# Five stages of a one-layer decoder step rebuilt: opening, first branch, output norm, router and end

### What does this kernel compute?

```
xn     = rmsnorm(x, norm1)                      # x / sqrt(mean(x*x) + 1e-6) * weight
P      = xn @ w_in                              # RWKV-7 columns, gated-DeltaNet columns, two gates
yA     = RWKV-7 branch(P), yB = gated DeltaNet branch(P)   # two recurrences with stored states
         # yB = rmsnorm(o, gdn_norm) * silu(z), per head of 128
h      = x + (sigmoid(gA) * (yA @ w_oA) + sigmoid(gB) * (yB @ w_oB)) @ w_o
xt     = rmsnorm(h, norm2)
group  = best of 4 by softmax(xt @ router_g + b); 2 best of its 8 experts by xt @ router_e + b
y      = rmsnorm(h + sum over the 32 experts of gate_e * (silu(xt @ wg) * (xt @ wu)) @ wd, norm_f)
```

### What does the change do?

In the **opening** x comes in two halves, norm1's weights in a small load of their own, and the rest of the parameters after the first weight tiles. PE multiplies ones thirteen times before the data is there. The sums of squares are formed for four quarters of the tokens in four column groups (80 columns each); root and reciprocal have 80 columns, a mask brings them on a diagonal, and one product spreads them. Tiles 0 and 1 multiply x times norm1 without the root, and DVE applies it when it evicts them. In the **first branch** tile 8 and the a/b products go ahead of the spread, and the state load comes in four pieces, each behind a weight tile. In the **output norm** the squares are taken chunk by chunk, gating is done in the rounds, the sums stand in four quarters of 72 columns, and the spread uses products of full height; w_oB's first three tiles go into the ring of w_oA. In the **router stage** the router products run unscaled between the w_o products, in two column halves; logits and tokens are scaled with the root afterwards; the squares are added on DVE, and narrow products give their sums by token. PE multiplies ones twelve and six times (`keep_busy`) while DVE chooses; selection and gather come ahead of the branch; h is the accumulator itself. At the **end** the last return has eight banks, squares follow each addition, the norm goes by quarters, and y is stored in four DMAs.

```diff
 # SP
-            sp.dma_start(xT[:, :, :], dram["xT"]).then_inc(S["ld_x"], 16)
-            sp.dma_start(par[:, :], dram["par"]).then_inc(S["ld_par"], 16)
+            sp.dma_start(xT[:, 0:4, :], dram["xT"][:, 0:4, :]).then_inc(S["ld_x"], 16)
+            sp.dma_start(par[:, 0:KD], dram["par"][:, 0:KD]).then_inc(S["ld_norm1"], 16)
+            sp.dma_start(xT[:, 4:, :], dram["xT"][:, 4:, :]).then_inc(S["ld_x1"], 16)
...
+            sp.dma_start(par[:, KD:], dram["par"][:, KD:]).then_inc(S["ld_par"], 16)
...
-            for par_, rows_ in halves:
-                sp.dma_start(SW[rows_, :, :, par_ * C:par_ * C + C], dram["wkv_in"][rows_]).then_inc(S["ld_sw"], 16)
-            load_in(20, GB_T + 2)
+            for piece in range(4):
+                load_in(20 + piece, 21 + piece)
+                par_, b = piece % 2, piece // 2 * 4
+                rows_ = halves[par_][1]
+                sp.dma_start(SW[rows_, b:b + 4, :, par_ * C:par_ * C + C], dram["wkv_in"][rows_, b:b + 4]).then_inc(S["ld_sw"], 16)
+            load_in(24, GB_T + 2)
...
-            load_oa(3, KD)
+            load_oa(3, KD + OB_RING)
...
-            sp.dma_start(ob_all.rearrange("p i k c -> p i (k c)"), dram["w_oab"][:, :, 1].rearrange("i p k c -> p i (k c)"))\
+            sp.dma_start(ob_all[:, OB_RING:].rearrange("p i k c -> p i (k c)"), dram["w_oab"][OB_RING:, :, 1].rearrange("i p k c -> p i (k c)"))\
...
-            sp.wait_ge(S["y_ready"], 1)
-            sp.dma_start(dram["y"], acc).then_inc(S["stores"], 16)
+            for k in range(0, KD, 2):
+                sp.wait_ge(S["out_ready"], 2 + k // 2)
+                sp.dma_start(dram["y"][:, k:k + 2], acc[:, k:k + 2]).then_inc(S["stores"], 16)
 # PE
-            pe.wait_ge(S["rms_sq"], 1)
+            for _ in range(13):
+                mm(bk(5, P), ones_at_start, ones_at_start, start=True, stop=True)
             for k in range(KD):
-                last = mm(bk(7, N), ones_at_start, t_sq[:, k, :], start=(k == 0), stop=(k == KD - 1))
+                if k % 4 == 0:
+                    pe.wait_ge(S["rms_sq"], k // 4 + 1)
+                for q in range(4):
+                    last = mm(bank[6][groups[q], 0:QN], ones_at_start[:, 0:B32], t_sq[:, k, quarters[q]],
+                              start=(k == 0), stop=(k == KD - 1))
...
-                        last = mm(bk(n % 2, N), w_ring[n % 2][:, k, :], xnT[:, k, :], start=(k == 0), stop=(k == KD - 1))
+                        last = mm(bk(n % 2, N), w_ring[n % 2][:, k, :], (xw if n < 2 else xnT)[:, k, :],
+                                  start=(k == 0), stop=(k == KD - 1))
...
-            project(0, 4)
+            project(0, 1)
+            pe.wait_ge(S["rms_root"], 2)
+            mm(bk(7, N), sel_q, rs_diag, start=True, stop=True).then_inc(S["rms_mm"], 1)
+            project(1, 4)
...
-            project(7, 8)
+            project(7, 9)
             # (the a/b products stand here now, the spread of the head norms behind them, then project(9, 12))
...
             for h in range(HG):
-                last = mm(bank[3][groups[h], 0:M], sum_g[:, 0, :], sqg_o[:, h, :], start=True, stop=True)
+                for q in range(4):
+                    last = mm(bank[3][groups[q], 0:QM], sum_g[h], sqg_o[:, h, QM * q:QM * q + QM], start=(h == 0), stop=(h == HG - 1))
...
-                mm(bk(4 + h, M), spread_g[groups[h], 0, :], srow[groups[h], 0:M], start=True, stop=True).then_inc(S["head_spread"], 1)
+                mm(bk(4 + h, M), row_g[:, h, :], o_diag, start=True, stop=True).then_inc(S["head_spread"], 1)
...
+            def route(pair):
+                pe.wait_ge(S["xt2"], 2 * pair + 2)
+                for part in range(2):
+                    for k in (2 * pair, 2 * pair + 1):
+                        rows_ = halves[k % 2][1]
+                        moving = xt2[:, k, 0:2 * P] if part == 0 else over(xt2[:, k, 2 * P:M], 4)
+                        last = mm(bank[5][rows_, 2 * P * part:2 * P + P * part], par[:, lo_r + 36 * k:lo_r + 36 * k + C], moving,
+                                  start=(pair == 0 and part == 0), stop=(pair == 3 and part == 1))
+                return last
 # (in the w_o loop, after tile j)
+                if j >= 2 and j % 2 == 0:
+                    route(j // 2 - 1)
+            route(3).then_inc(S["rt_lin"], 1)
+            pe.wait_ge(S["rms_sq"], 3 + KD)
+            for m in range(2):
+                mm(bank[7][:, m:m + 1], h_sq[:, 0, m * P:m * P + P], K("ones")[:, 0:1], start=(m == 0), stop=False)
+            for q in range(4):
+                last = mm(bank[7][groups[q], 2:3], h_sq[:, 0, 2 * P:M], K("ones")[:, 0:1], start=False, stop=True)
...
+            def keep_busy(times):
+                for _ in range(times):
+                    mm(bk(7, P), K("ones"), K("ones"), start=True, stop=True)
+            pe.wait_ge(S["rms_root"], 4)
+            keep_busy(12)
             pe.wait_ge(S["rt_member"], 1)
             # (place products, then)
+            keep_busy(6)
+            pe.wait_ge(S["xtok"], 6)
+            pe.wait_ge(S["sp_sel"], 1)
+            gather()
             pe.wait_ge(S["flag"], 1)
...
+                for j in range(KD):
+                    mm(bk(j, M), ye[:, j * P:j * P + P], selT[:, 0:M], start=True, stop=True).then_inc(S["sp_comb"], 1)
...
             for k in range(KD):
-                last = mm(bk(7, M), K("ones"), xt2[:, k, 0:M], start=(k == 0), stop=(k == KD - 1))
+                pe.wait_ge(S["rms_sq"], 4 + KD + k)
+                for q in range(4):
+                    last = mm(bank[0][groups[q], 0:QM], K("ones")[:, 0:B32], y_sq[:, k, QM * q:QM * q + QM], start=(k == 0), stop=(k == KD - 1))
+            pe.wait_ge(S["rms_root"], 6)
+            mm(bk(1, M), spread_g[:, 0, :], row_tmp[:, 0:M], start=True, stop=True).then_inc(S["rms_mm"], 1)
 # ACT (take_outputs)
+                ins = A(sqg_o[:, :, lo - COL_S:c * C + C - COL_S], bk(7, HG, C)[:, :, lo - c * C:], ACT.Square)
                 A(oT[:, :, c * C:c * C + C], bk(7, HG, C), ACT.Copy).then_inc(S["o_sb"], 1)
 # DVE
+            def evict_scaled(n):
+                dve.wait_ge(S["proj_done"], n + 1)
+                TT(proj[:, n, :], bk(n, N), rs[:, :], ALU.mult).then_inc(S["psum_free"], 1)
...
+                if c:
+                    gate_outputs(c - 1)     # STT oT * gdn_norm * silu(z) of one chunk, at the end of its round
...
+                TS(xt2[:, j, 0:M], hT[:, j, :], W("norm2")[:, j:j + 1], None, ALU.mult).then_inc(S["xt2"], 1)
+                for k in (range(1, j) if j == 2 else (j - 1,) if j > 2 else ()):
+                    add_square(k)
...
+            dve.wait_ge(S["rms_root"], 3)
+            V.reciprocal(rs_tok, rs_tok).then_inc(S["rms_root"], 1)
+            step(TT(rt, bk(6, 3, 36), spread(rs_tok, 36), ALU.mult))
...
+            select(0)
             step(V.tensor_reduce(flag_f, bank[6][:, 3 * E:4 * E], AX.X, ALU.max))
-            CP(acc, hT).then_inc(S["acc_init"], 1)
```

More of the change, by code:

```diff
@@ L90, in constants @@
     put("spread_r", (i % B32)[:, None] == (i // C)[None])
-    put("sum_g", np.broadcast_to(np.arange(2)[:, None] == np.arange(B32)[None], (P, 2, B32)))
+    put("hot", np.tile(np.arange(2 * B32) == B32 - 1, (P, 1)))
+    put("fold", i[:, None] % C == np.arange(36)[None])
+    put("quarter", i[:, None] // B32 == np.arange(4)[None])
     put("spread_g", np.broadcast_to((i % B32)[:, None, None] == np.arange(2)[None, :, None], (P, 2, P)))
-    for row in (0, B32):
+    for row in range(0, P, B32):
         put("row_g", np.broadcast_to((h[:, None, None] == h[None, :, None]), (HG, HG, P)), row)
@@ L553, in _ @@
             last.then_inc(S["head_sum"], 1)
-            project(7, 8)
+            project(7, 9)
+            wab = W("ab").rearrange("p (k c) -> p k c", k=KD)
+            for k in range(KD):
+                last = mm(bank[2][0:36, 0:N], wab[:, k, :], xnT[:, k, :], start=(k == 0), stop=(k == KD - 1))
+            last.then_inc(S["ab_done"], 1)
             pe.wait_ge(S["head_inv"], 1)
@@ L730, in _ @@
             for t in range(8):
-                last = mm(bank[2][groups[t % 4], 0:N], sum_g[:, t // 4, :], sqg[:, t, :], start=(t < 4), stop=(t >= 4))
+                last = mm(bank[2][groups[t % 4], 0:N], sum_g[t // 4], sqg[:, t, :], start=(t < 4), stop=(t >= 4))
             last.then_inc(S["head_sum"], 1)
@@ L937, in _, with gather @@
             last.then_inc(S["rt_pos"], 1)
+            def gather():
+                for k in range(KD):
+                    for m in range(2):
+                        mm(bank[2 + k % 4][:, k // 4 * P:k // 4 * P + P], xtok[:, m, k * P:k * P + P],
+                           sel[:, m].rearrange("p s c -> p (s c)"), start=(m == 0 and k < 4), stop=False)
+                for k in range(KD):
+                    rows_ = slice(B32 * (k % 4), B32 * (k % 4) + B32)
+                    last = mm(bank[2 + k % 4][:, k // 4 * P:k // 4 * P + P], xtok[rows_, 2, k * P:k * P + P],
```

(12 more changed lines are left out.)

253 lines of the change are left out of this document (144 added, 109 removed).

### What does the profiler show before the change?

The page is one execution under the profiler, slowest core; times in us unless marked ns, Lnnn a source line. Parts: engine busy times, 40 slices in busy tenths (PEclk is TensorE's granted clock), DMA queues, the critical chain, the costliest instruction groups (busy, mean ns, idle before and its releaser), DMA issues.

```text
span 1022.0 us, 13216 instructions
## 1 busy us (share of the span) xinstructions
PE 935.8 (92%) x5370; PEld 564.7 (55%) x5370; DVE 377.9 (37%) x818; ACT 180.3 (18%) x351; POOL 39.0 (4%) x89
## 2 busy tenths in 40 slices
PE   4979989989989699699689999999999999999994
PEld 2646757777567467477454555544455554445552
DVE  2265699646568435431510222211122220112223
ACT  2332001225431111101211111110111111011111
POOL 0000322400020000000000000000000000000000
PEclk8989999979889789799789999999999999999998
DMA  4322263202514131576129999999999999999931
GB/s 200 103 62 83 65 144 112 87 17 52 181 42 124 53 108 32 212 313 219 49 116 413 418 419 428 416 419 417 415 417 417 430 416 418 417 417 415 426 156 48
DMA packets 34965, 247.66 MB, mean 242 GB/s; under 512 B 11632, under 2 KB 12784, under 8 KB 22000
## 3 DMA queue, kind: packets, MB, share of 16 engines
q1 hardware_dynamic: 34928, 247.14, 61.6%
HBM read 242.21 MB, written 4.92 MB: 242 GB/s over the span
## 4 chain that ended last, share of the span: by engine, by line
PE 84%; DVE 8%; DMA 3%; ACT 3%; issue 1%; SPq 0%; DVEq 0%; ACTq 0%
PE bank L988 33%; PE bank L514 12%; PE bank L975 6%; PE bank L1023 6%; PE bank L523 3%; PE bank L898 3%; PE bank L888 2%; PE bank L818 2%; PE bank L979 1%; PE bank L660 1%; DVE sb_arena L1500 1%; DVE sb_arena L1497 1%; DMA sb_arena<-w_in 1%; PE bank L1006 1%; DMA sb_arena<-w_oab 1%
## 5 line engine op out<-in xcount | busy, mean ns | idle before, releaser
L988 PE MATMUL bank<-sb_arena 128*64 128x512 f32 x1536 | 333.9, 593 | 2.4 <-ACT sb_arena L1285 1.4
L988 PEld LDWEIGHTS bank<-sb_arena 128*64 128x64 f32 x1536 | 110.7, 136 | 213.5 <-issue 213.5
L514 PE MATMUL bank<-sb_arena 128*128 128x320 f32 x480 | 138.8, 450 | 10.1 <-DMA sb_arena<-w_in 5.1
L1880 DVE TENSOR_TENSOR sb_arena<-sb_arena,bank 128x512 f32<-128x512 f32 x16 | 11.0, 688 | 305.0 <-PE bank L988 305.0
L514 PEld LDWEIGHTS bank<-sb_arena 128*128 128x128 f32 x480 | 93.9, 198 | 53.1 <-issue 12.2
L1875 DVE TENSOR_TENSOR sb_arena<-sb_arena,bank 128x288 f32<-128x288 f32 x128 | 58.1, 455 | 82.4 <-PE bank L1023 78.4
L975 PEld LDWEIGHTS bank<-sb_arena 128*128 128x128 f32 x544 | 64.3, 197 | 17.3 <-issue 17.3
L975 PE MATMUL bank<-sb_arena 128*128 128x128 f32 x544 | 67.5, 283 | 4.2 <-DVE sb_arena L1860 4.2
L523 PE MATMUL bank<-sb_arena 128*128 128x288 f32 x256 | 68.3, 426 | 0.6 <-DMA sb_arena<-w_gab 0.6
L1023 PE MATMUL bank<-sb_arena 128*128 128x288 f32 x256 | 65.5, 408 | 1.2 <-ACT sb_arena L1298 1.2
L523 PEld LDWEIGHTS bank<-sb_arena 128*128 128x128 f32 x256 | 50.1, 200 | 19.7 <-issue 3.4
(11 more groups left out here) (353 smaller groups left out, 862.1 us busy)
## 6 DMA issues: line engine op xcount, KB each, us to landing
sb_arena<-w_gu SPq DMA_DIRECT2D x64, 2048.0 KB, 15.2
sb_arena<-w_dn SPq DMA_DIRECT2D x32, 2048.0 KB, 10.8
sb_arena<-w_in SPq DMA_DIRECT2D x30, 512.0 KB, 3.6
sb_arena<-w_gab SPq DMA_DIRECT2D x16, 512.0 KB, 3.7
sb_arena<-w_o SPq DMA_DIRECT2D x8, 512.0 KB, 3.6
sb_arena<-gdn_in SPq DMA_DIRECT2D x1, 2048.0 KB, 11.1
sb_arena<-w_oab SPq DMA_DIRECT2D x8, 256.0 KB, 2.7
gdn_s<-sb_arena SPq DMA_DIRECT2D x1, 2048.0 KB, 6.3
```

The source lines that it names most:

```text
L514: last = mm(bk(n % 2, N), w_ring[n % 2][:, k, :], xnT[:, k, :], start=(k == 0), stop=(k == KD - 1))
L988: last = mm(bank[b][half, :], rows[:, k, half], weights(s, k), start=(k == 0), stop=(k == n_k - 1))
```

### How long did it take before?

| | |
|---|---|
| median of 3 runs | 1014.36 us (1012.6 to 1020.14) |
| profiled execution | 1023.82 us, span 1022.0 us |
| PE busy | 935.8 us (92%), 5370 passes |
| DVE, ACT, POOL busy | 377.9, 180.3, 39.0 us |
| DMA | 247.66 MB, mean 242 GB/s |
| chain that ended last | PE 84%, DVE 8%, DMA 3%, ACT 3% |

### What did the forecast say?

The expert loop, with TensorE and DMA busy, is left alone; gains lie in six stretches outside where TensorE waits or runs slowly. Stage terms sum to -57.7 us: 966.1 profiled, 956.7 as a median, range 946 to 974.

### Did it help?

The kernel now needs 5.1% less time.

The changed kernel takes **964.98 us** (median of 4 runs, 963.04 to 965.79); the kernel before, run beside it, 1016.76 (1012.6 to 1020.14). The ratio is 0.949, 95% interval 0.9445 to 0.9534: faster, inside the range on record (946 to 974), just outside the narrower one that the forecast gave itself (950 to 964), and 8.3 us above its number. The profiled execution of the changed kernel took 963.04 us (span 961.1).

A forecast was written before the change was run, and what follows sets the result against it.

The forecast's parts named there:

- Opening: Start to the projections: halved x, narrow sums and tile 0 without the root end the fourth tile at 26.3, -14.2 us.
- rival of narrow products one after another: Narrow sums and router pieces run serially, not side by side: +5.5 us, 962; chance 0.08.
- Head norms: First branch: tile 8 and a/b products ahead of the spread remove a 6.3 us wait and lower clock, -8.3 us.
- State load: Before the recurrence: late weight tile and widened eviction gaps return to 4.31 us each, -7.2 us.
- four pieces go behind one weight tile each: State load: each state piece is issued behind the tile PE needs next; carries the stage's -7.2 us.
- Output norm: Last output piece through w_oB: shorter norm path and w_oB at full clock, -7.8 us.
- w_o: w_o loop: +0.5 us for the third tile queued behind other loads, +2.0 for three router pieces moved in.
- DMA releasing PE in w_o: Listed sign that the forecast is wrong: in the w_o stage PE is released by DMA.
- Router: Last w_o product to first expert product: shorter norm path, position stretch and gather, -16.5 us.
- the gather at full clock: Router: gather takes 3.77 us as later in the loop, not 6.09, -2.3 us.
- The first rival: Router: products of ones do not hold the clock, so positions and gather run slowly; +6.3 us, 963; chance 0.20.
- End: Last additions to the span's end: squares after each addition, norm and store by quarters, 10.8 instead of 17.0, -6.2 us.

The follow-up runs named there:

- experiment 1: The kernel before, profiled and run again with no edit: median 1017.64 us, profiled span 1015.9.
- experiment 7: Changed kernel with the head norms' spread put back between tiles 7 and 8: median 970.02 us, its stretch 36.8 us instead of 27.7.
- experiment 10: Kernel before with 40 unused columns added at the end of the table of constants: median 1013.08 us, ratio to before 0.9941.
- experiment 6: Changed kernel with the 4 MB load of the first pair's second weight matrix issued behind w_o's last tile: median 962.89 us, ratio 0.9459.
- experiment 2: Changed kernel without the twelve and six products of ones in the router stage: median 965.64 us, w_o to first expert product 24.3 us instead of 21.5.
- experiment 8: Changed kernel with all four 256 KB state pieces issued ahead of the weight tile again: median 969.04 us, stage 86.6 us instead of 85.0.
- experiment 5: Changed kernel with the 4 MB load behind w_o's last tile and longer ones in the router, output norm and second block inverse waits: median 964.06 us.

### Why was the prediction right, and where it was not?

The sum of stages was nearly right: 57.7 forecast, 54.8 measured against the profile in which the unedited stretch agrees, 55.1 against the first one without that stretch. The median is 8.3 us over the forecast: 2.9 is that gap; 3.5 is the base, since the median of 27 later runs of before is 1017.83 and not 1014.36; the remaining 1.9 is within the changed kernel's own spread. The 9.5 us between the first profile and the median, left unexplained on record, are in the main the 5.7 us of TensorE's level behind the recurrence's start (experiment 1) and these 3.5 of a base that three runs put too low. Two of the record's additions are off: the pieces of the end add to 10.6 and not 10.8, and w_oB would end at 444.0 and not 444.3; neither matters. Part of the agreement is luck, as the state load, the router and the end show.

- **Opening**: right, by the mechanism forecast. Sums run side by side, 32 passes in 0.76. The rival of narrow products one after another is out: 24 ns a pass, columns included, and 0.75 us for 8 passes with as many columns. The Trainium skill (TensorEngine Tiling, Performance Considerations) says that each matmul has an overhead of about 60 cycles, by the prediction's estimate 25 ns a pass; with four column groups side by side the trace does not show it on top of the columns, as 24 more passes cost 0.01 us. The thirteen ones are worth 1.3 us, not 2.0. The third tile's weights were in time in this profile; in three others with this opening PE waits 0.3 to 0.9 us for them, inside the 0 to 1.3 on record.
- **Head norms**: right; the order alone is worth 9.1 us (experiment 7), and VectorE was not late next.
- **State load**: right in size, wrong in cause. The step "four pieces go behind one weight tile each" is worth 1.3 to 1.6 us of the 5.7 to 6.4, not 7.2. Most of the rest came with the longer table of constants (experiment 10), a line of the diff to which the sum gave no term. That the size came out is luck.
- **Output norm**: right within 0.5. The spread took its slow price, 3.7 us, as allowed for.
- **w_o**: the mis-sized term, +4.6 against +2.5. The wait for the third tile took the upper end of its bounds, 1.8 instead of 0.5, and went when 4 MB of the 9.7 MB ahead of it were moved behind it (experiment 6); the router pieces took 0.80 each instead of 0.65. DMA releasing PE in w_o was on the list of what would show it wrong, and it did.
- **Router**: right in sum, 21.1 us from the end of w_o, as the forecast counts, against about 20 to 21, but the step "the gather at full clock" failed: 4.4 us, not 3.77, with the lower level for its beginning and for the second ones. The first rival came true in part. It priced the lost clock at +6.3; with no ones at all the stage loses 2.8 (experiment 2). Whether the step holds does not depend on this code alone. In experiments 7 and 8, with the same router code, the lower level came earlier, in the turning of the tokens (2.80 us instead of 1.51), and the gather ran at full clock. PE in experiment 8:
```profile
461.94 3.81 PE L998 MATMUL bank<-sb_arena 128*128 128x128 f32 x32
```
- **End**: -6.1 by cancellation. The wait of 1.7 us in the last sums was in no row of before at that place; the other pieces came out that much cheaper, the quarter of the store above all, 2.1 us where 3.3 was taken.

### What carries over to other kernels?

Split the span at the first rows of stages and compare those: a chance of several us in one stage hides gains of 2 to 9 us in another, and a median of four runs does not show gains of 2 or 3 us. Read the stage behind the edited one as well: it can take a gain back. When a stage's gain fits the forecast, undo that edit alone before believing its cause. And a transfer that is needed late belongs behind the small ones that are needed soon, whichever is asked for first; here that is worth 1.9 us in its own stage.

### What was not expected of the hardware?

- 40 columns that nobody reads, and that shift addresses, went with a rise from about 170 to 222 GB/s in a window in which the state and a weight tile were loaded, and changed the kernel by 0.6%.
- PE can stand 1.3 to 1.8 us with nothing that releases it, at a place that moves with the number of instructions ahead of it; 52 fewer removed it. That it waits for its own program is the reading that fits.
- TensorE fell to its lower level with PE waiting no more than 0.41 us in the 8 us before (experiment 5), and the same code ran at either level in different executions: the router stage took 20.3 to 23.1 us, the unedited stretch behind the recurrence's start 158.8 to 172.1.
